# Four staging buffers in place of two for the later value tiles of the differential layers

**Profiler page.** The page is one execution under the profiler, slowest core; times in us unless marked ns, Lnnn a source line. Parts: engine busy times, 40 slices in busy tenths (PEclk is TensorE's granted clock), DMA queues, the critical chain, the costliest instruction groups (busy, mean ns, idle before and its releaser), DMA issues.

```text
span 2002.5 us, 36775 instructions; the slowest of 8 cores (1987.2 to 2002.5 us)
## 1 busy us (share of the span) xinstructions
PE 1867.7 (93%) x13169; PEld 945.1 (47%) x13308; DVE 970.6 (48%) x1541; ACT 1091.4 (55%) x1612; POOL 317.4 (16%) x425
## 2 busy tenths in 40 slices
PE   1798999999999988999999999999999998899999
PEld 1244666444444455444444366654444444544444
DVE  1685555733124378533248745564322436864311
ACT  2677999532017687632038799964311768963200
POOL 1452111000005400000015411100000350000000
PEclk8898999999999989999999999999999998999999
DMA  9687655366338872386355675544834677325451
GB/s 184 136 163 159 117 100 97 60 123 121 73 63 150 181 230 78 61 149 107 67 90 127 175 136 100 105 84 83 144 69 85 116 178 215 110 43 95 79 121 43
DMA packets 61449, 231.20 MB, mean 115 GB/s; under 512 B 18144, under 2 KB 18272, under 8 KB 42848
## 3 DMA queue, kind: packets, MB, share of 16 engines
q0 software_dynamic: 35504, 160.53, 46.4%
q1 hardware_dynamic: 25776, 68.32, 9.8%
HBM read 346.36 MB, written 37.75 MB: 192 GB/s over the span
## 4 chain that ended last, share of the span: by engine, by line
PE 70%; ACT 12%; DMA 8%; issue 6%; DVE 3%; POOL 0%; ACTq 0%; DVEq 0%; SPq 0%; another core or an unknown queue 0%; POOLq 0%
PE ps L930 22%; PE ps L916 22%; ACT work L1015 7%; PE ps L722 6%; PE ps L904 6%; PE ps L785 4%; PE ps L729 3%; DMA nk<-work 3%; DMA nv<-vst 2%; PE ps L767 2%; DMA slab<-w_qk 2%; PE ps L690 1%; DMA slab<-w_ada 1%; ACT work L1033 1%; PE ps L872 1%
## 5 line engine op out<-in xcount | busy, mean ns | idle before, releaser
L916 PE MATMUL ps<-hT,slab 128*128 128x512 bf16 x2002 | 443.6, 379 | 5.3 <-ACT hT L974 2.8
L930 PE MATMUL ps<-work,slab 128*128 128x512 bf16 x2005 | 440.6, 379 | 2.3
L1015 ACT ACTIVATE work<-ps 128x1024 bf16<-128x1024 f32 x320 | 304.8, 1024 | 24.5 <-PE ps L767 24.3
L930 PEld LDWEIGHTS ps<-work,slab 128*128 128x128 bf16 x2048 | 200.4, 98 | 241.6
L916 PEld LDWEIGHTS ps<-hT,slab 128*128 128x128 bf16 x2048 | 199.4, 98 | 242.6 <-issue 4.6
L722 PE MATMUL ps<-hT,slab 128*128 128x512 bf16 x1004 | 244.8, 385 | 17.6 <-DMA slab<-w_qk 10.2
L785 PE MATMUL ps<-work 128*128 128x129 bf16 x2560 | 205.0, 222 | 1.9 <-issue 0.8
L1248 DVE SCALAR_TENSOR_TENSOR xT_sb<-ps,modT,xT_sb 128x512 f32<-128x512 f32 x64 | 48.0, 751 | 303.9 <-PE ps L930 303.9
L785 PEld LDWEIGHTS ps<-work 128*128 128x128 bf16 x2560 | 148.4, 98 | 74.6 <-issue 67.5
L963 ACT ACTIVATE sqs<-xT_sb 128x512 bf16<-128x512 f32 x70 | 43.4, 628 | 239.5 <-DVE xT_sb L1248 225.9
L722 PEld LDWEIGHTS ps<-hT,slab 128*128 128x128 bf16 x1024 | 100.6, 99 | 140.9 <-issue 26.8
(11 more groups left out here) (136 smaller groups left out, 2156.0 us busy)
## 6 DMA issues: line engine op xcount, KB each, us to landing
slab<-w_fc POOLq DMA_DIRECT2D x64, 1024.0 KB, 8.7
slab<-w_ada POOLq DMA_DIRECT2D x48, 1024.0 KB, 9.4
slab<-w_qk POOLq DMA_DIRECT2D x16, 1024.0 KB, 10.7
nk<-work SPq DMA_DIRECT2D x64, 256.0 KB, 4.4
nv<-vst SPq DMA_DIRECT2D x64, 256.0 KB, 4.0
tabs<-bias SPq DMA_DIRECT2D x16, 896.0 KB, 6.3
hT<-bias SPq DMA_DIRECT2D x16, 896.0 KB, 5.1
slab<-w_v POOLq DMA_DIRECT2D x8, 1024.0 KB, 10.1
```

The source lines that it names most:

```text
L916: ins = e.matmul(bank(n % 4), slab(it)[:, kc * 512 + (f % 4) * 128:kc * 512 + (f % 4) * 128 + 128], h3[:, kc, half(hf)], start=kc == 0, st ...
L930: ins = e.matmul(bank(g % 4), slab(it)[:, kc * 128:(kc + 1) * 128], h1T[:, kc, half(hf)], start=kc == 0, stop=kc == 31)
L1015: e.activation(out=PT[(n % 160 + 4) % 6], in_=ps[:, 1024 * (n % 2):1024 * (n % 2) + 1024], func=AF.Exp, scale=0.125)._wait_ge(sd_mm, n + 1 ...
```

**Starting point.**

| what | value |
|---|---|
| time, median of 3 runs | 2001.59 us (1999.08 to 2145.84) |
| the profiled execution | 2004.07 us, span 2002.5 us on core 2 |
| spans of the 8 cores | 1987.2 to 2002.5 us |
| granted clock, mean of a core | 0.980 (core 2) to 0.991 |
| TensorE matmul busy | 1867.7 us, 93% of the span |
| ScalarE busy | 1091.4 us, 55% |
| value stores `nv<-vst` | x64, 256 KB each, median 4.0 us from issue to landing |
| key stores `nk<-work` | x64, 256 KB each, median 4.4 us |
| `nv<-vst` in the chain that ended last | 2% of the span |

**Reference program.**

```
for l in range(DEPTH):
    mp = modulation(cond_ctx, w_ada[l], b_ada[l])
    hp = rms_norm(yp, norm_mix_g[l]) * (1 + mp[1]) + mp[0]
    if l % N_MIXERS == 0:
        qp, kp, vp = diff_qkv(hp, w_qkv_diff[i], q_norm_diff_g[i], k_norm_diff_g[i])
        op = diff_attend(qp, kp, vp, lam, lambda_init, subln_g[i])
        new_dk.append(kp...)
        new_dv.append(vp)
        ...
    else:
        ...
    yp = mlp_residual(yp, mp[3], mp[4], mp[5], norm_mlp_g[l], w_fc1[l], w_fc2[l])
```

**Modification.** In layers 0 and 2 the value tiles 8 to 15 go through four buffers, n % 4, of which the third and fourth are the two `tw` buffers; all other value tiles keep the two buffers. Each buffer gets a semaphore for its stores, and the waits are counted by the list `v_buf`. VectorE waits for the casts and the stores of the layer before it writes its first normed output tile into a `tw` buffer. The order of the work is the same.

```diff
+    v_buf = [n % 4 if n // 16 % 2 == 0 and n % 16 >= 8 else n % 2 for n in range(16 * DEPTH)]
+
+    def v_stores(b, n):
+
+        return 16 * v_buf[:n].count(b)
+
...
-        vst = [vst2[:, 0:512], vst2[:, 512:1024]]
+        vst = [vst2[:, 0:512], vst2[:, 512:1024], tw[0][:], tw[1][:]]
...
-        v_mm, v_act, v_bf, v_st = sem("v_mm"), sem("v_act"), sem("v_bf"), [sem("v_st0"), sem("v_st1")]
+        v_mm, v_act, v_bf, v_st = sem("v_mm"), sem("v_act"), sem("v_bf"), [sem("v_st%d" % i) for i in range(4)]
...
                     e.wait_ge(v_act, n + 1)
-                    e.dma_start(out=nv_d[l][t * 128:(t + 1) * 128, half(s)], in_=vst[n % 2]) \
-                        .then_inc(v_st[n % 2], 16)
+                    e.dma_start(out=nv_d[l][t * 128:(t + 1) * 128, half(s)], in_=vst[v_buf[n]]) \
+                        .then_inc(v_st[v_buf[n]], 16)
...
                     else:
-                        src = vst[n % 2].rearrange("p (h e) -> p h e", h=4)
+                        src = vst[v_buf[n]].rearrange("p (h e) -> p h e", h=4)
                         e.tensor_copy(out=V1d[:, t, 4 * s:4 * s + 4, 0:128], in_=src)
                         ins = e.tensor_scalar(Vsd[:, t, 4 * s:4 * s + 4, 0:128], src, flag[:, 0:1], None, op0=ALU.mult)
...
                 elif kind == "v":
+                    if v_buf[n] in v_buf[:n]:
+                        e.wait_ge(v_bf, max(k for k in range(n) if v_buf[k] == v_buf[n]) + 1)
+                        e.wait_ge(v_st[v_buf[n]], v_stores(v_buf[n], n))
                     if n >= 2:
-                        e.wait_ge(v_bf, n - 1)
-                        e.wait_ge(v_st[n % 2], 16 * (n // 2))
                         if is_na(it[1]) and n % 16 >= 2:
                             e.wait_ge(v_ex, 16 * (it[1] // 2) + n % 16 - 1)
-                    e.activation(out=vst[n % 2], in_=bank(ring_bank(it)), func=AF.Copy) \
+                    e.activation(out=vst[v_buf[n]], in_=bank(ring_bank(it)), func=AF.Copy) \
                         ._wait_ge(v_mm, n + 1).then_inc(v_act, 1)
...
                     elif part == 2:
                         if u == 0:
                             e.wait_ge(n_h, 16 * (2 * l + 1))
+                            e.wait_ge(v_bf, 16 * (l + 1))
+                            for b in (2, 3):
+                                e.wait_ge(v_st[b], v_stores(b, 16 * (l + 1)))
                         if U >= 2:
                             e.wait_ge(ed_tr, U - 1)
                         e.tensor_tensor(out=twb[U % 2][:, 0:512].rearrange("p (b n) -> p b n", b=4),
```

More of the change, by code:

```diff
@@ L534, in sync_program @@
                     e.dma_start(out=y_d[:, m, half(hf)], in_=xT[:, m, half(hf)]).then_inc(y_st, 16)
-            e.wait_ge(v_st[0], 16 * 8 * DEPTH)
-            e.wait_ge(v_st[1], 16 * 8 * DEPTH)
+            for b in range(4):
+                e.wait_ge(v_st[b], v_stores(b, 16 * DEPTH))
             e.wait_ge(k_st[0], 16 * 8 * DEPTH)
@@ L606, in pool_program @@
                     if is_na(l):
-                        src = vst[n % 2].rearrange("p (h e) -> p h e", h=8)
+                        src = vst[v_buf[n]].rearrange("p (h e) -> p h e", h=8)
                         ins = e.tensor_copy(out=V1n[:, t, 8 * s:8 * s + 8, 0:64], in_=src)
@@ L1111, in dve_program @@
                     g, h = t % 4, 1 - t // 4
-                    src = vst[n % 2][32 * (3 * h):32 * (3 * h) + 32, :].rearrange("p (h e) -> p h e", h=8)
+                    src = vst[v_buf[n]][32 * (3 * h):32 * (3 * h) + 32, :].rearrange("p (h e) -> p h e", h=8)
                     e.tensor_copy(out=Vsn[32 * g:32 * g + 32, 2 + h, 8 * sl:8 * sl + 8, 0:64], in_=src) \
@@ L1209, in dve_program @@
                         e.wait_ge(v_ex, 16 * (l // 2 + 1))
-                        e.wait_ge(v_st[0], 16 * 8 * (l + 1))
-                        e.wait_ge(v_st[1], 16 * 8 * (l + 1))
+                        for b in range(2):
+                            e.wait_ge(v_st[b], v_stores(b, 16 * (l + 1)))
                     if t % 48 >= 4:
```

**Predicted.** The last two value tiles hold up the first exponentials, and ScalarE paces attention from there. 3.8 + 2.6 + 1.0 = 7.4 us off 2001.6 gives 1994 us, 8 times in 10 between 1988 and 2001.

**Effect.** New time over old: 0.9960, so close to no change.

The changed kernel took 1992.42 us (median of 6 runs, 1990.11 to 2039.45) against 2000.34 us for the kernel before (6 runs): a ratio of 0.9960, 95% interval 0.9946 to 0.9974, or 8 us less (5 to 11). Undisturbed runs alone are counted in every ratio and mean here. The slowest core of the profiled execution is core 3 now, with a span of 1994.2 us; it was core 2 with 2002.5 us.

What follows compares the result with a forecast made beforehand.

Steps and rivals of the forecast that it cites:

- Main cause: Start of attention in layers 0 and 2: copies of the last value tiles, held by a store, delay the first exponentials.
- First terms: From last value matmul to first exponential: four buffers take 3.8 us from layer 0 and 2.6 us from layer 2.
- Clock term: First exponentials behind the idle stretch: without the gap the clock may hold, up to 1 us per layer, 0.5 counted.
- the shift as passed on to the end: Attention behind the first exponentials: ScalarE paces it, so the earlier start should reach the end; no loss counted.
- strongest way to the other side: Attention start: stores and earlier weight loads collide with key stores; nothing gained, or up to 3 us lost, 2004 us.
- The step on VectorE's new waits: Before VectorE's first product into the norm's buffers: the new waits stand over ten exponentials behind the last copy, costing nothing.

**Why the prediction was right in its time and wrong in two of its terms.**

The change stages the last four value tiles of each differential layer in four buffers in place of two. The forecast was 1994 us (1988 to 2001) from 2001.6; measured were 1992.42, against 2000.34 for the kernel before in the same runs: 8 us less.

**Main cause, as forecast.** The attention could not start before ScalarE had copied the last value tiles out of PSUM, and the copies of the third and fourth tile waited for the stores of the first and second to leave their buffers. Before, the first exponential stood 4.17 us (layer 0) and 3.77 us (layer 2) behind the last value matmul, mean of eight cores; with four buffers 0.53 us. With four buffers and only the wait for the store two tiles earlier put back, all of the gain was gone (ratio 1.0004, first exponential 4.25 and 4.00 us behind). With only the wait for the cast put back (GpSimd's copy of a value tile into bf16) it stood 2.42 us behind: the store was the last of the two to end, the cast the next. With the change in layer 0 alone, layer 0 kept its whole gain and layer 2 had none.

On the store's length: the Trainium skill, DMA: Bandwidth & Descriptors, "Anatomy of one DMA", puts about 2.0 us of a DMA down to a fixed part, most of it the receipt from the memory written, and gives a fit of 2.0 us plus the bytes over 436 GB/s, for DMAs that GpSimd issues. An estimate by it for 256 KB is 2.6 us; the value stores here, issued by SyncE, took a median of 4.0 us from issue to landing before, and the chain of waits held 5.85 us of one in layer 0. The output stores of the same kernel, also 256 KB from SyncE, took a median of 2.0 us. So the estimate lies between the two, and the same bytes took 2.0 or 4.0 us by where in the kernel they went; how a store's time is divided no run here shows.

**First terms: right in size.** Forecast were 3.8 us less in layer 0 and 2.6 in layer 2, read from the slowest core before (core 2); that core gained 3.96 and 2.70 at the start, the mean of the cores 3.64 and 3.24, together 6.9 us.

**Clock term: too small.** Forecast was 0.5 us per layer from a granted clock that stays up when the idle stretch goes, on the ground that TensorE stays thinly used. Measured, the nine exponentials behind the start took 9.15 and 9.88 us before and 8.12 and 8.50 after: 2.4 us for both layers, where 1.0 was counted. (On core 2, from which it was counted, the clock was 0.82 in both layers after, and only 0.2 us came.) They ran at a clock of 0.65 to 0.81 on every core before. After, the clock was 1.00 in 13 of 16 cases, 2.4 GHz throughout, and 0.82 in the other three: the reason given was true of three. In the kernel before with its idle time filled by unused matmuls, the stretch took 8.0 to 8.1 us in the 9 cases in which the clock stayed up, and 9.3 to 10.4 in the 7 in which it fell, with the late start unchanged; the mean span of the cores fell by 1.6 us over ten runs. That the clock carries this part rests on these comparisons: in the kernel before, the changed one and the filled one the stretch took 7.9 to 8.2 us wherever the clock stayed at 1.00, and 8.8 to 10.4 wherever it fell. The Trainium skill, TensorE: Matmul & The Clock Gate, "What's actually happening", has two states of the array, 1.2 GHz idle and 2.4 GHz busy, set by how busy it has lately been; the traces agree: the records of the granted clock hold 0.5 and 1 of full speed and nothing between, and the means of 0.65 to 0.82 are stretches with some time at either.

**Missing term: what is given back.** The forecast took the shift as passed on to the end, attention being paced by ScalarE, and put any loss behind the start at nothing. That step does not hold as it was put. In 130 us of steady attention on core 2 before (200 to 330 us) TensorE was busy 124.8 us and ScalarE 121.0, and from 195 to 335 us ScalarE waited 9.6 us for TensorE, TensorE 4.3 us for ScalarE. So TensorE has the least room there, and a stop of it delays the rest. Of the earlier start, 2.2 us were lost again within the attentions of the profiled execution: from the first score on the cached keys to the last score it took 155.96 and 156.31 us before, 156.95 and 157.53 after. TensorE stood for 2.6 us per core in stops for which the view of the waits names no releaser, 1.0 before. The DMA records show what they go with. Every one of the 91 such stops in the attentions of the eight kernels profiled here ended 0.8 to 1.6 us after a 16 KB transfer of the DMA queue labelled `instruction` had ended, and one of 1.4 us lay inside a group of like matmuls whose first had run. So TensorE waited, by this timing, for its next instructions.

With the next layer's two bias loads put off to the end of the attention, the second such transfer of layer 0 ended 18.3 us after the first exponential in place of 19.7, the stops fell to 0.4 us and the stages from the last value matmul to the last score to 164.6 and 164.5 us (165.6 and 166.6 changed), ratio 0.9937. The loads beside them have a part in it. That the earlier start raised their cost is not shown beyond the single executions that were profiled: the changed kernel's had the longest mean span of its five comparable runs, and with the loads put off in both kernels the change was worth as much (7.5 us on the mean of the cores, standard error 0.7, against 8.1, 0.8, with them in place).

The forecast's strongest way to the other side, stores and weight loads colliding with the key stores that the exponentials wait for, did not come: the first exponential followed the last value matmul by 0.53 us on every core.

**Two terms lean against each other.** The clock brought 1.4 us more than counted, and a loss of 2.2 was not counted: 6.9 + 2.4 - 2.2 = 7.1 us by the stages of the profiled execution, where 7.4 were forecast. Over all comparable runs the mean core took 8.1 us less (standard error 0.8), so a loss nearer to 1 us is left, set against the 9.3 gained at the start. The slowest core took 8 us less (5 to 11). The forecast lies near the time partly by that luck. The step on VectorE's new waits held: none of its waits in the changed attention names a store.

**What to carry to other kernels.**

Where a phase begins with the last buffers of the phase before being drained, count the buffers for that end and not for the mean: here two buffers served twelve spread-out tiles and cost 3 to 5 us at the last four, and two more that were idle just then mended it. Price an idle stretch of TensorE by the clock behind it as well, from rows at either level. And ask what transfers stand beside a phase in which TensorE has no room: here two loads that were needed much later cost some 1.8 us on the mean core, and could wait until the queues had emptied.

**What the runs showed that was not expected.**

- With only the cast wait put back, TensorE idled some 2.4 us, and the clock was 0.65 to 0.82 over the next 9 us on all cores and in both layers. With a start 0.53 us behind the last value matmul it still fell in 9 of 40 cases (3 of 16 in the changed kernel, 1 of 8 with the change in layer 0 alone, 5 of 16 in the changed kernel with the bias loads put off).
- TensorE had stops of up to 1.8 us for which the view of the waits names no releaser, most of them at the same seven places of its program, and each ended 0.8 to 1.6 us after a 16 KB transfer of the `instruction` queue. Two loads of 896 KB fewer beside that stretch took most of them away (2.6 to 0.4 us per core in the changed kernel, 1.0 to 0.2 in the kernel before). A DMA share near 1.0 alone did not bring them.
- The mean span of the eight cores scattered by 1.0 to 2.4 us from run to run (standard deviation), the time of the slowest core mostly by more, up to 5.5. It settled what the ratio left open: filling TensorE's idle time in the kernel before was worth 1.6 us (standard error 0.5), where the ratio's interval holds 1.
